# Order of weight splits and activations on ScalarE in a mixture-of-experts stage

## The diff under test

ScalarE's list gets one order for both kinds of item: the first split of each group stands ahead of the SiLU, and both splits of the next item's chunks stand ahead of the outputs. The two PSUM places of the second block's down sums are exchanged. SyncE's first loads in the expert stage wait for a later semaphore, set when VectorE is in its first item. VectorE makes the running count of two-block items after the first split of weights and of rows and around `last_gates`, no longer ahead of them.

```diff
-        y2_sums = a_ps[:, 1, :], acc[0][1]
+        y2_sums = acc[0][1], a_ps[:, 1, :]
...
-            sp.wait_ge(x_low.sem, x_low.at(0, 0))
+            sp.wait_ge(x2_turned.sem, x2_turned.at(0, 1))
             sp.dma_start(k.final_g[:, :], k.d["final_g"].partition_broadcast(P)).then_inc(k.fg_loaded.sem, 16)
...
             def item(i, blocks):
                 high(i, HIGHS - 1)
                 for g in range(4):
-                    if blocks == 2 or g == 0:
-                        silu(i, g)
-                        high(i, 2 * g + HIGHS)
-                    else:
-                        high(i, 2 * g + HIGHS)
-                        silu(i, g)
+                    high(i, 2 * g + HIGHS)
+                    silu(i, g)
                     high(i, 2 * g + HIGHS + 1)
...
                 high(i, CH + 2)
-                if blocks == 1:
-                    high(i, CH + 3)
+                high(i, CH + 3)
                 out(i, 0)
                 out(i, 1)
-                if blocks == 2:
-                    high(i, CH + 3)
                 high(i, CH + 4)
...
+            low(0, 0)
+            dve.wait_ge(x_high.sem, x_high.at(0, 0))
+            rest_x()
             dve.memset(subs[:, 0:1], 0)
             dve.tensor_copy(kinds[:, :], k.items[:, 2 * ITEMS:3 * ITEMS]).then_inc(k.list_made, 1)
+            last_gates(dve, k, y[:, 512:512 + TOP_K * N_EXPERTS].rearrange("p (a b) -> p a b", b=N_EXPERTS))
             dve.wait_ge(k.list_made, SUBS_COUNTED - 2)
...
             dve.tensor_copy(subs[:, 1:], run[:, :]).then_inc(k.list_made, 1)
-            low(0, 0)
-            dve.wait_ge(x_high.sem, x_high.at(0, 0))
-            rest_x()
-            last_gates(dve, k, y[:, 512:512 + TOP_K * N_EXPERTS].rearrange("p (a b) -> p a b", b=N_EXPERTS))
```

## The program it belongs to

```python
def expert_block(args):
    tok, e = args
    xb = u[tok]
    gu = xb @ w_gu[e] + b_gu[e]
    gate = jnp.minimum(gu[:, :D_FF], SWIGLU_LIMIT)
    up = jnp.clip(gu[:, D_FF:], -SWIGLU_LIMIT, SWIGLU_LIMIT)
    act = (up + 1) * gate * jax.nn.sigmoid(SWIGLU_ALPHA * gate)
    return act @ w_down[e] + b_down[e]
```

## The kernel as it stood

| what | value |
|---|---|
| time before, median of 3 runs | 2250.42 us (2246.2 to 2260.05) |
| the profiled execution's own time | 2260.05 us |
| its span in the trace | 2258.4 us |
| TensorE busy | 2127.6 us (94%) |
| VectorE busy | 1735.1 us (77%) |
| ScalarE busy | 1376.6 us (61%) |
| DMA, mean | 257 GB/s |

### Profiler output for the unedited kernel

How to read it: one execution, slowest core, us unless ns; L and a number is a source line. 1 busy time by engine, 2 the same in 40 slices (tenths; PEclk the granted TensorE clock), 3 DMA queues, 4 the chain that set the end, 5 groups by cost and what they waited for, 6 DMA issues and landing times. The chain is left out here.

```text
span 2258.4 us, 41865 instructions
## 1 busy us (share of the span) xinstructions
PE 2127.6 (94%) x13448; PEld 1740.0 (77%) x13449; DVE 1735.1 (77%) x2138; ACT 1376.6 (61%) x1617; POOL 532.0 (24%) x579
## 2 busy tenths in 40 slices
PE   7999999989778999989989989989999999999998
PEld 7987877768567778868868877778887777888884
DVE  5427666877676689779879877679999778999987
ACT  4324665544364567657657655567777457777775
POOL 0000000003342132322422322223332232333331
PEclk9999999989789999999999999999999999999997
DMA  4110112138765699869879877689999679999997
GB/s 161 41 47 34 57 43 76 66 120 161 214 248 210 244 362 381 314 264 376 311 270 378 311 271 263 248 322 352 383 375 355 229 263 377 365 385 360 383 355 291
DMA packets 115476, 579.43 MB, mean 257 GB/s; under 512 B 23367, under 2 KB 34816, under 8 KB 55898
## 3 DMA queue, kind: packets, MB, share of 16 engines
q1 hardware_dynamic: 92618, 540.33, 63.3%
q0 software_dynamic: 22800, 38.33, 6.8%
HBM read 551.26 MB, written 38.98 MB: 261 GB/s over the span
## 5 line engine op out<-in xcount | busy, mean ns | idle before, releaser
L2431 DVE TENSOR_TENSOR wl<-raw,wh 128x2048 fp32r<-128x2048 f32 x459 | 1037.8, 2284 | 44.0 <-ACT wh L2339 18.0
L2339 ACT ACTIVATE wh<-raw 128x2048 fp32r<-128x2048 f32 x461 | 872.9, 1912 | 278.2 <-DMA raw<-in_w_experts 266.8
L2259 PE MATMUL sums<-wh,xl 128*128 128x512 f32 x1216 | 482.0, 396 | 8.0 <-DVE wl L2431 8.0
L2260 PE MATMUL sums<-wl,xh 128*128 128x512 f32 x1216 | 481.1, 396 | 0.0
L2261 PE MATMUL sums<-wh,xh 128*128 128x512 f32 x1216 | 480.7, 395 | 0.0
L2189 POOL DMA_INDIRECT h_dram<-y,pairs_mine x47 | 139.3, 2964 | 725.8 <-ACT y L2371 723.0
L2259 PEld LDWEIGHTS sums<-wh,xl 128*128 128x128 f32 x1216 | 233.9, 192 | 54.2 <-DVE wl L2431 8.4
L2260 PEld LDWEIGHTS sums<-wl,xh 128*128 128x128 f32 x1216 | 233.0, 192 | 50.7
L2261 PEld LDWEIGHTS sums<-wh,xh 128*128 128x128 f32 x1216 | 232.3, 191 | 50.3
L2259 PE MATMUL sums<-wh,al 128*128 128x512 f32 x608 | 250.3, 412 | 7.6 <-DVE al L2466 7.6
L2260 PE MATMUL sums<-wl,ah 128*128 128x512 f32 x608 | 238.3, 392 | 0.0
(11 more groups left out here) (385 smaller groups left out, 3300.0 us busy)
## 6 DMA issues: line engine op xcount, KB each, us to landing
raw<-in_w_experts SPq DMA_DIRECT2D x462, 1024.0 KB, 7.5
raw<-in_w_chan SPq DMA_DIRECT2D x20, 512.0 KB, 3.3
o_gate<-in_x SPq DMA_DIRECT2D x8, 512.0 KB, 5.7
raw<-in_w_out SPq DMA_DIRECT2D x8, 512.0 KB, 4.5
ht<-in_x SPq DMA_DIRECT2D x8, 512.0 KB, 6.2
h_dram<-ht SPq DMA_DIRECT2D x8, 512.0 KB, 6.4
u_dram<-ut SPq DMA_DIRECT2D x8, 512.0 KB, 8.8
h_all<-h_dram SPq DMA_DIRECT2D x8, 512.0 KB, 6.7
```

What stands on the lines that cost most here:

```text
L2259: pe.matmul(out, lo[:, n, :], w_hi[:, kk, :], start=g >= 4 and n == 0, stop=False)
L2260: pe.matmul(out, hi[:, n, :], w_lo[:, kk, :], start=False, stop=False)
L2339: nc.scalar.activation(wh[ch % HIGHS][:, :, :], raw[ch % RAW][:, :, :], ACT.Copy).then_inc(h_split.sem, 1)
L2431: dve.tensor_tensor(wl[ch % LOWS][:, :, :], raw[ch % RAW][:, :, :], wh[ch % HIGHS][:, :, :], ALU.subtract).then_inc(l_split.sem, 1)
```

## Forecast, written ahead of the run

The prediction took TensorE to bound the expert items of one block, with the change acting mainly on nine two-block items. It summed 2250 + 81 (those items) + 4 (SyncE's later loads) = 2335 us, range 2290 to 2370.

## On the chip

Change in run time: +3.1%.

| kernel | time, median | ratio to before |
|---|---|---|
| before | 2250.42 us (2246.2 to 2260.05) | |
| after | 2322.46 us (2319.85 to 2322.68) | 1.0308, 95% interval 1.0255 to 1.0362 |

The change makes the kernel 72 us slower. The two profiled executions lie 55.4 us apart in their spans (2258.4 and 2313.8 us), because the profiled one of before was the longest of its three (2260.05 us) and the profiled one of after (2315.5 us) was shorter than the three in the table.

The account below looks back on a forecast made before the run.

Parts of the forecast that it names:

- The loop: Two-block items: wait and 1.92 us split ahead of SiLU delay turning, next second-block product and load; TensorE stands 3.1 us, repeating.
- The later groups: Each two-block item: three stalls of 3.1 us and some 2 us for the fourth group, 11 us in all.
- The waits that before already had: Two-block items: about 5 us each already waited (46.5 us over nine); new waits replace part, leaving 9 of 11 us.
- Net per item: Two-block items: 9 us more in each, nine times, 81 us.
- the later outputs: The split put ahead of the last output: about a microsecond in some items, inside the range.
- The once-only 4 us for SyncE's later loads: SyncE's first loads in the expert stage: starting later may cost 4 us once.
- One-block items gain nothing: Items with a single block: no gain, because their SiLU has slack.
- The other side: Rival: chunks in place at the SiLU, earlier splits feed VectorE, 46.5 us waits halve, 2225 us; faster given 0.05.

## Looking back

### Why the prediction was right, and where its terms were off

The main cause is the order of ScalarE's list in two-block items: the split of a chunk, with its wait for the load, now stands ahead of the SiLU. With this order alone put into the kernel before, the time went from 2246.26 to 2320.37 us, 74 us; with everything else of the change and the old order it stayed at 2244.12 us. The order costs only because the load itself waits for TensorE, whose second-block product must read the old chunk first. With the second block reading a fixed tile and the loads freed, both orders took 2176 us.

- **The loop.** The prediction said that the wait for the chunk and the split move ahead of the SiLU, and that the late turning delays the next second-block product and the next load, so the stall repeats in every group. That held: TensorE waited for the activations once in each of the nine two-block items before (20.2 us in all), and four times in each after (72.5 us).
- **The later groups: the mis-sized term.** Three full stalls of 3.1 us and 2 us for the fourth group, 11 us in all, were forecast. Over the nine items the four waits were 3.2, 1.8, 1.9 and 1.1 us in the mean, 8.1 us together; the first of them ranged from 2.1 to 5.1 us. One row of one landing, 6.12 us, had been used for all groups. After the change the chunk landed 6.3 us after the product in the mean of the first groups (5.1 to 8.1 us), but 5.0 to 5.2 us after it in all of the others.
- **The waits that before already had: misread.** The prediction laid 46.5 us of waits for the activations on the nine two-block items, some 5 us each, and took off 2 us for the part that is replaced. Only 20.2 us lie in those items, 2.2 us each; the rest is in others. The 2 us come near this by luck.
- **The clock, which the prediction left out.** In a two-block item after the change, TensorE stood for 2.94 us and then ran at a granted clock of 0.50 (1.2 GHz); a second-block product took 3.64 us in place of 1.93. Over the nine items its busy time rose from 459.4 to 476.2 us for the same 5220 matmuls, 1.9 us per item, while the mean granted clock there fell from 0.97 to 0.95.
- **Net per item.** 9 us more per two-block item were forecast, all of it waiting. The traces show 8.0 us: 5.8 us of waits for the activations, 1.9 us of slower work and 0.3 us of other waits. (Among these, TensorE's wait at the start of the next item grew from 13.0 to 23.3 us over the nine, about the microsecond each that was named for the later outputs, and other waits shrank.) The runs with the order alone changed give 74 / 9 = 8.2 us. The lower waits and the unforeseen slower work offset each other in part, so the sum came nearer than its terms, and that is luck.
- **The once-only 4 us for SyncE's later loads.** The first item did grow, from 48.9 to 52.7 us, and to 52.0 us with all of the change but the two-block order. No run parts SyncE's loads from the moved list work, and in the whole the cost does not show: without the two-block order the kernel was 2 us under before, with an interval that includes no change at all. Of the 13 us between the forecast of 2335 and the measured 2322 us, 4 are this term and 7 the nine items (81 us forecast, 74 measured); the rest is within the noise.
- **One-block items gain nothing: left open.** In the traces the 27 items between the first and the last took 1008.7 us before and 1005.8 us with the two-block order alone changed, but 985.3 us after the change and 993.7 us with all of it but that order. So both traces with the new one-block order are shorter by 12 us or more, against the forecast. These are single executions, and the times with that order (2244.12 against 2246.26 us) did not move clear of noise.
- **The other side.** The rival was that chunks are in place when the SiLU comes due, so that earlier splits would save time. As the kernel is, ScalarE waited up to 7.34 us for a chunk in the two-block item that was read. And where the loads were freed and the chunks were early, the earlier split saved nothing either (2175.92 and 2175.85 us).

The Trainium skill, page "TensorE: Matmul & The Clock Gate", section "Part 1: The HAM clock gate (the "warmup" mystery)", says that a monitor of how busy TensorE is lets its clock run at 1.2 or at 2.4 GHz. The trace agrees, with a granted clock of 0.50 after a stand of 2.94 us and 1.00 while it was kept busy. The Trainium skill's page "DMA: Bandwidth & Descriptors", section "Rules for kernel authors", advises to issue a DMA early and wait on its semaphore late. The runs agree: waiting late, behind the SiLU, is worth 74 us, and with the loads issued early the order no longer matters.

### What to carry to other kernels

On an engine that works through one list in order, put the short step that another engine is waiting for ahead of any step that may have to wait for a load, even if that engine has idle time in plenty: here 40% idle did not help. Before changing such an order, follow the load back to what releases its buffer. If the release hangs on the engine that the delayed step feeds, the delay goes round a loop and returns in every group; if the load runs free, the order may not matter at all.

### What the hardware showed that was not expected

A wait of two or three microseconds can cost TensorE more than its length. In one two-block item after the change the matmuls that followed a stand of 2.94 us ran at a granted clock of 0.50, and one product took 3.64 us in place of 1.93 us; after a stand of 1.98 us in the same item it took 3.11 us. Not every such wait does: in another two-block item, which begins near 958 us, stands of 2.11, 1.94 and 1.95 us were each followed by a product of 1.93 us. And the tie between loads and second block was dear in the kernel before already: freed of it, with the second block's weights replaced by a fixed tile, the kernel took 2176 us, 70 us less than before, and TensorE's wait for the activations fell from 47.1 us to 1.8 us.
